# Two query panels and the transposed keys kept on chip for a layer's second tile, with a ring of 8 gathered rows

### Which function is being tuned?

```python
def _peer_ffn(h, w_q, sub_keys, u, v):          # h (1, 256, 1024), w_q (1024, 2048)
    qh = (ht @ w_q).reshape(T, 8, 2, 128)
    s = jnp.einsum('thcd,hcnd->thcn', qh, sub_keys)      # sub_keys (8, 2, 128, 128)
    s_a, i_a = lax.top_k(s[:, :, 0], 16)
    s_b, i_b = lax.top_k(s[:, :, 1], 16)
    # the 16 best of the 256 sums s_a + s_b give idx and, by a softmax, gate
    act = jax.nn.gelu(jnp.einsum('td,thkd->thk', hb, u[ib]), approximate=False)
    return jnp.einsum('thk,thkd->td', gb * act, v[ib])

for layer in range(4):
    x = x + mixer[layer % 3](rmsnorm(x))
    x = x + _peer_ffn(rmsnorm(x), w_q[layer], keys[layer], u[layer], v[layer])
```

### Which lines change?

The first two of a layer's four query panels go into a buffer `held` of their own and are loaded for the first tile only. The keys are loaded and transposed for the first tile only, and the transposed keys lie in a buffer `keyst` of their own. To make room the ring has 8 slots in place of 16, `acc` is gone (VectorE's sums are added in `x` itself, and a copy of `x` at beat 20 goes away), and `one` shares the place of `cand`. A held panel waits for no slot of `wring`, only for the second tile's use of the layer before.

```diff
-RING = 16
+RING = 8
...
-ACC_AT = 20
...
-        out += [("keys", j), ("score_q", j)]
+        out += [("score_q", j)] if t else [("keys", j), ("score_q", j)]
...
+HELD = 2
+def is_held(name):
+    return name[1] == "query" and name[2] < HELD
+
 W_ORDER = [(turn, *name) for turn in range(TURNS) for name in panels_of(turn)]
-W_N = {name: (n % 2, n // 2) for n, name in enumerate(W_ORDER)}
+W_SLOTS = [name for name in W_ORDER if not is_held(name)]
+W_N = {name: (n % 2, n // 2) for n, name in enumerate(W_SLOTS)}
...
-        fg = sb("fg", [P, 9728])
+        fg = sb("fg", [P, 9216])
+        held = sb("held", [P, HELD, KT * PANEL])
-        acc = sb("acc", [P, D])
-        one_ = sb("one", [P, 2, TOPK, TOPK])
+        one_ = cand_
+        keyst = sb("keyst", [P, 2 * D])
...
-        KEYST = cut(4096, 2048).rearrange("p (c n) -> p c n", c=16)
+        KEYST = keyst[:, :].rearrange("p (c n) -> p c n", c=16)
...
-            for n, name in enumerate(W_ORDER):
+            n = -1
+            for name in W_ORDER:
+                if is_held(name):
+                    turn, _, j = name
+                    if turn % TILES:
+                        continue
+                    if turn:
+                        ps, use = PP_N[turn - 1, "query", j]
+                        sp.wait_ge(pp_full[ps], use + 1)
+                    src = A["pk_w_q"][turn // TILES].rearrange("(k p) (n c) -> n p k c", p=P, c=PANEL)[j]
+                    sp.dma_start(held[:, j, :].rearrange("p (k c) -> p k c", k=KT), src).then_inc(held_in[j], 16)
+                    continue
+                n += 1
...
-                    r = beat % RING
+                    r = place(turn, beat)          # (turn * BEATS + beat) % RING
...
             def weight(name, kt=4):
 
+                if is_held(name):
+                    pe.wait_ge(held_in[name[2]], 16 * (name[0] // TILES) + 16)
+                    return held[:, name[2], :].rearrange("p (k c) -> p k c", k=kt)
...
-                    turn_to((T, "keys", j), [KEYS[:, 4 * j + i, :] for i in range(4)])
+                    if T % TILES == 0:
+                        if j == 0:
+                            pe.wait_ge(keys_in, due(keys_in, 16))
+                        turn_to((T, "keys", j), [KEYS[:, 4 * j + i, :] for i in range(4)])
...
-                act.dma_start(KEYS, A["pk_keys"][l].rearrange("h c n d -> n (h c) d")).then_inc(keys_in, 16)
+                if T % TILES == 0:
+                    act.dma_start(KEYS, A["pk_keys"][l].rearrange("h c n d -> n (h c) d")).then_inc(keys_in, 16)
...
-                if beat == ACC_AT:
-                    dve.tensor_copy(acc[:, :], x[:, t, :]).then_inc(vd_used, 1)
...
-                    dve.scalar_tensor_tensor(acc[:, :], ring[:, r, :], act_v[:, t, n:n + 1], acc[:, :],
+                    dve.scalar_tensor_tensor(x[:, t, :], ring[:, r, :], act_v[:, t, n:n + 1], x[:, t, :],
                                              ALU.mult, ALU.add).then_inc(vd_used, 1)
...
-                dve.tensor_tensor(x[:, t, :], VA[:, :], acc[:, :], ALU.add).then_inc(x_done, 1)
+                dve.tensor_tensor(x[:, t, :], VA[:, :], x[:, t, :], ALU.add).then_inc(x_done, 1)
```

More of the change, by code:

```diff
@@ L135, in sums_done @@
 def sums_done(turn, n):
-    return turn * (1 + SLOTS // 4) + 1 + n // 4 + 1
+    return turn * (SLOTS // 4) + n // 4 + 1
 def products_done(turn, n):
@@ L147, in landed, with place @@
     return 16 * ((turn * BEATS + beat) // RING + 1)
+def place(turn, beat):
+    return (turn * BEATS + beat) % RING
 HG_ORDER = (2, 3, 0, 1, 4, 5, 6, 7)
@@ L398, in trunk @@
         half_used = sem("half_used")
+        held_in = [sem(f"held_in{j}") for j in range(HELD)]
         pp_full = [sem(f"pp_full{s}") for s in range(2)]
@@ L518, in source @@
                 return w_o.rearrange("(h k p) c -> h p k c", p=P, k=4)[rest[0]]
-            for n, name in enumerate(W_ORDER):
+            n = -1
[11 more added lines that the diff above has]
+                n += 1
                 slot, _ = W_N[name]
                 if n >= 2:
-                    whole = released_by(W_ORDER[n - 2])
+                    whole = released_by(W_SLOTS[n - 2])
                     if whole is None:
-                        sp.wait_ge(half_used, used[W_ORDER[n - 2]])
+                        sp.wait_ge(half_used, used[W_SLOTS[n - 2]])
                     else:
@@ L596, in background @@
                 done = products_done(turn, n)
-                pe.wait_ge(land[beat % RING], landed(turn, beat))
+                pe.wait_ge(land[place(turn, beat)], landed(turn, beat))
                 pe.wait_ge(diag_ready, done)
@@ L600, in background @@
                     last = pe.matmul(VA[:, c * PANEL:(c + 1) * PANEL], diag[:, (done - 1) % DIAGS, :],
-                                     ring[:, beat % RING, c * PANEL:(c + 1) * PANEL], start=(n == 0),
+                                     ring[:, place(turn, beat), c * PANEL:(c + 1) * PANEL], start=(n == 0),
                                      stop=(n == SLOTS - 2), skip_group_check=True)
@@ L879, in queries @@
                     panel((T, "query", j), B["query", j], True)
-                    if j == 0:
-                        pe.wait_ge(keys_in, due(keys_in, 16))
-                    turn_to((T, "keys", j), [KEYS[:, 4 * j + i, :] for i in range(4)])
+                    if T % TILES == 0:
+                        if j == 0:
+                            pe.wait_ge(keys_in, due(keys_in, 16))
+                        turn_to((T, "keys", j), [KEYS[:, 4 * j + i, :] for i in range(4)])
                     at(B["score_q", j])
                     taken_pp(T, "query", j)
-                    taken_tp(T, "keys", j)
+                    if T % TILES == 0:
+                        taken_tp(T, "keys", j)
                     slot, use = TP_N[T, "score_q", j]
@@ L1134, in queries @@
                         exponents(T, 0)
-                    at(B["query", j] + 3)
-                    to_features((T, "keys", j), KEYST[:, quads, :])
+                    if T % TILES == 0:
+                        at(B["query", j] + 3)
+                        to_features((T, "keys", j), KEYST[:, quads, :])
                     at(B["query_take", j])
@@ L1208, in background @@
                 phase, n = ORDER[beat]
-                r = beat % RING
+                r = place(turn, beat)
                 if phase == 0:
@@ L1218, in background @@
                     dve.wait_ge(w_ready, turn * HEADS + n // TOPK + 1)
-                    dve.wait_ge(vd_used, sums_done(turn, n) - 1)
-                    dve.scalar_tensor_tensor(acc[:, :], ring[:, r, :], act_v[:, t, n:n + 1], acc[:, :],
+                    if sums_done(turn, n) > 1:
+                        dve.wait_ge(vd_used, sums_done(turn, n) - 1)
+                    dve.scalar_tensor_tensor(x[:, t, :], ring[:, r, :], act_v[:, t, n:n + 1], x[:, t, :],
                                              ALU.mult, ALU.add).then_inc(vd_used, 1)
```

### What did one profiled run look like?

The page is one execution under the profiler, slowest core; times in us unless marked ns, Lnnn a source line. Parts: engine busy times, 40 slices in busy tenths (PEclk is TensorE's granted clock), DMA queues, the critical chain, the costliest instruction groups (busy, mean ns, idle before and its releaser), DMA issues.

```text
span 3449.8 us, 29414 instructions
## 1 busy us (share of the span) xinstructions
PE 2696.5 (78%) x9449; PEld 1463.9 (42%) x9449; DVE 2411.8 (70%) x5053; ACT 699.0 (20%) x1430; POOL 2042.5 (59%) x2062
## 2 busy tenths in 40 slices
PE   6868788777887888787887888878778787894657
PEld 5553444334533345543354433544335543451222
DVE  4488855976769776684566845668867588579764
ACT  2121311222112222111112111112222122221111
POOL 0056756557565675745657456564675647667776
PEclk9889999789988999899988899998989899997899
DMA  6499999999999999999999999999999999999999
GB/s 215 174 406 409 409 399 408 409 406 409 400 403 409 403 405 401 408 409 408 402 397 409 406 404 408 392 409 406 395 398 406 409 408 401 400 379 410 373 407 378
DMA packets 387031, 1353.23 MB, mean 392 GB/s; under 512 B 35344, under 2 KB 35584, under 8 KB 386880
## 3 DMA queue, kind: packets, MB, share of 16 engines
q0 software_dynamic: 295280, 1074.26, 78.7%
q1 hardware_dynamic: 85648, 262.22, 19.6%
q10 hardware_dynamic: 5952, 14.88, 1.3%
HBM read 1350.17 MB, written 1.05 MB: 392 GB/s over the span
## 4 chain that ended last, share of the span: by engine, by line
DMA 46%; PE 22%; DVE 16%; POOL 10%; issue 5%; ACT 0%; DVEq 0%; SPq 0%; POOLq 0%; PEldq 0%
DMA ring<-in_pk_v,idx 34%; PE VA L600 12%; DMA ring<-in_pk_u,idx 10%; POOL ring L579 10%; DVE ring L1214 6%; PE PP L661 3%; PE PP L712 2%; PE PP L682 2%; PE PP L667 1%; DMA wring<-in_pk_w_q 1%; DVE acc L1220 1%; DMA wring<-in_hg_w_in 1%; DVE nidx L1483 1%; DVE small L1483 1%; PE PP L688 1%
## 5 line engine op out<-in xcount | busy, mean ns | idle before, releaser
L600 PE MATMUL VA<-ring,diag 128*128 128x512 f32 x3072 | 1571.7, 653 | 550.1 <-DMA ring<-in_pk_v,idx 525.3
L1214 DVE CUSTOM_DVE_ANT_0 ring<-ring,HP 128x1024 f32<-128x1024 f32 x1024 | 1230.7, 1218 | 614.5 <-DMA ring<-in_pk_u,idx 600.2
L579 POOL DMA_INDIRECT ring<-in_pk_v,idx x1024 | 1019.2, 995 | 795.3 <-PE VA L600 445.7
L579 POOL DMA_INDIRECT ring<-in_pk_u,idx x1024 | 1017.4, 994 | 599.1 <-issue 251.9
L600 PEld LDWEIGHTS VA<-ring,diag 128*128 128x128 f32 x3072 | 590.8, 204 | 1368.6 <-DMA ring<-in_pk_v,idx 728.0
L1220 DVE SCALAR_TENSOR_TENSOR acc<-ring,act_v,acc 128x1024 f32<-128x1024 f32 x256 | 328.8, 1284 | 244.4 <-DMA ring<-in_pk_v,idx 237.8
L936 ACT ACTIVATE diag<-ident,act_v 128x128 f32<-128x128 f32 x768 | 282.2, 395 | 1012.8 <-PE VA L600 838.8
L682 PE MATMUL PP<-wring,hT 128*128 128x512 f32 x704 | 326.2, 618 | 17.9 <-DMA wring<-in_at_w_in 15.3
L661 PEld LDWEIGHTS PP<-hT,wring 128*128 128x128 f32 x2048 | 239.9, 194 | 34.7 <-issue 22.2
L661 PE MATMUL PP<-hT,wring 128*128 128x128 f32 x2048 | 241.0, 277 | 7.2 <-DMA wring<-in_pk_w_q 4.1
L688 PE MATMUL PP<-hT,wring 128*128 128x128 f32 x1536 | 200.7, 298 | 49.9 <-DMA wring<-in_hg_w_in 31.9
(11 more groups left out here) (206 smaller groups left out, 1684.7 us busy)
## 6 DMA issues: line engine op xcount, KB each, us to landing
wring<-in_hg_w_in SPq DMA_DIRECT2D x32, 2048.0 KB, 14.4
wring<-in_pk_w_q SPq DMA_DIRECT2D x32, 2048.0 KB, 19.7
wring<-in_rt_w_in SPq DMA_DIRECT2D x24, 2048.0 KB, 14.1
wring<-in_at_w_in SPq DMA_DIRECT2D x18, 2048.0 KB, 15.1
wring<-in_hg_w_out SPq DMA_DIRECT2D x8, 2048.0 KB, 14.0
ring<-in_pk_u,idx POOLq DMA_INDIRECT x1024, 17.5
ring<-in_pk_v,idx POOLq DMA_INDIRECT x1024, 17.9
wring<-in_rt_w_out SPq DMA_DIRECT2D x8, 2048.0 KB, 14.3
```

Of the source, the lines that this page charges most:

```text
L579: pool.indirect_dma_start(ring[:, r, :], None, src, bass.IndirectOffsetOnAxis(ap=idx[:, turn % TILES, n:n + 1], axis=0), element_offset=tu ...
L600: last = pe.matmul(VA[:, c * PANEL:(c + 1) * PANEL], diag[:, (done - 1) % DIAGS, :], ring[:, beat % RING, c * PANEL:(c + 1) * PANEL], star ...
L1214: dve.tensor_tensor_reduce(ring[:, r, :], ring[:, r, :], HP[:, :], 1.0, 0.0, ALU.mult, ALU.add, act_v[:, t, n:n + 1]).then_inc(u_used, 1)
```

### What were the times without the change?

| | |
|---|---|
| median of 3 runs | 3449.14 us (3448.94 to 3452.71) |
| the profiled execution | 3451.63 us, span 3449.8 us |
| PE busy | 2696.5 us (78%) |
| PEld busy | 1463.9 us (42%) |
| DVE busy | 2411.8 us (70%) |
| ACT busy | 699.0 us (20%) |
| POOL busy | 2042.5 us (59%) |
| DMA | 1353.23 MB, mean 392 GB/s |
| chain of waits | DMA 46%, PE 22%, DVE 16%, POOL 10%, issue 5% |

### What was predicted before the run?

The DMA engines were taken to bound the kernel: 3449 us less 51 us for 21 MB saved is 3398 us, plus 120 us of stalls from the halved ring is 3518 us. Predicted 3515 us, range 3405 to 3680 us.

### Did it help?

Slower: a run takes 1.9% more time than it did.

| | before | after |
|---|---|---|
| median | 3450.76 us (4 runs, 3448.94 to 3452.71) | 3519.91 us (4 runs, 3504.89 to 3526.97) |
| ratio | | 1.0194, 95% interval 1.0166 to 1.0221 |
| profiled execution, span | 3451.63 us, 3449.8 us | 3524.61 us, 3522.8 us |
| PE, DVE, POOL busy | 78%, 70%, 59% | 78%, 68%, 58% |
| DMA | 1353.23 MB, mean 392 GB/s | 1332.24 MB, mean 378 GB/s |

What follows compares the result with a forecast made beforehand.

Steps and rivals of the forecast that it cites:

- The DMA engines bound the kernel, and 21 MB at 409 GB/s are 51 us, all on the path: Loads of query panels and keys in four second tiles: 21 MB fewer, 51 us saved, 3398 us if the engines stay full.
- With half the ring the DMA queue runs down; some 120 us: Gathers through the ring: eight slots can't hold 10.5 in flight plus 5.5 landed or waiting; stalls add 120 us.
- weights in flight: Weight panels being loaded during the stalls: they hide whatever stall time exceeds the 120 us counted.
- Most of GpSimd's issues wait, during VectorE's key routing, for a row that VectorE has not read: In each of 32 key routings, most of the six gathers issued 1.25 us apart would wait for the unread row.
- 120 stalls of about 1 us: At key, pair and row routing and TensorE's foreground chunks: some 120 stalls, each draining the queue about 1 us, 120 us.
- The way to the other side: Weight panels fill gaps, most stalls stay under 10 us of outstanding rows; saving arrives bar 10 us: about 3408 us; faster 0.25.

### Why was the prediction right in direction and size, and wrong in what stalls?

**Main cause.** The change made the kernel 69 us slower (3450.8 to 3519.9 us) because a ring of 8 gathered rows keeps too few gathers outstanding to keep the DMA engines, the kernel's limit, supplied. Cutting the ring from 16 to 8 in the kernel before, with nothing else changed, cost 93 us (3542.5 us). The saved loads are worth 51.2 us with 16 slots: the changed kernel with 16 slots, its second tiles using panels already loaded in place of the held ones, took 3398.5 us (and with 12 slots 3408.9 us, 10 us more). Of that 51.2 us some 28 are lost again beside the ring of 8, mostly because the held panels are loaded too early to fill gaps. So 121 us lie between 3398.5 us and the changed kernel.

**"The DMA engines bound the kernel, and 21 MB at 409 GB/s are 51 us, all on the path": right.** 51.2 us were measured, and 1332.24 MB against 1353.23 MB read.

**"With half the ring the DMA queue runs down; some 120 us": right in size for the whole, in part by luck, with two things in it that were not told apart.** The ring alone cost 93 us. Some 18 of the other 28 us come from how the change times its loads. The held panels wait for no slot, so a first tile's four query panels are all issued before the query stage, where three of the four used to go out; over two stretches of 20 us in that stage of the second turn the changed kernel moves 311 and 311 GB/s, the kernel before with a ring of 8 363 and 403, and the kernel before 402 and 409. With the panels issued no earlier than in the old order, and nothing else changed, the changed kernel took 3502.3 us, those 18 us less. The prediction counted on weights in flight to hide part of the stalls and did not see that the change takes them away from the stage that needs them. The remaining 10 us are within the noise and are not explained by a run.

**"Most of GpSimd's issues wait, during VectorE's key routing, for a row that VectorE has not read": wrong, the step that failed.** In the changed kernel's trace GpSimd issues five gathers at 1.24 us steps through such a block (1350.1 to 1355.1 us), as it did before, and over 31 such blocks it starts 103 gathers (100 before). What did come true is that the engines lack work in some of these blocks: in 6 us of steady issue within this one, after a pause of about 3 us for TensorE in both kernels, they move 277 GB/s, and 390 before. Over all 31 it is 367 against 403 GB/s, some 17 us in 191 (an estimate), a small part of the 121. Cutting the blocks gave little back. Doing every routing step in two halves gave back only 10 us (3509.4 us), at the edge of the noise. Cutting TensorE's foreground products into pieces of 2.4 us gave nothing back (3532.6 us), and both cuts together gave 3524.4 us, though the longest waits of GpSimd shrank from 7.7 and 7.9 us to 4.8 and 6.1 us. What the traces show in its place: GpSimd's pauses are of the same kind in both kernels (for TensorE 239 of them before and 266 after, for VectorE's dot products 248 and 299; 1.4 us on average and 7.9 us at most in both). By an estimate from median landing times, with 16 slots some 10.5 gathers are in flight on average, 13 us of transfers at 1.28 us each (512 KB at 409 GB/s), which is more than the longest pause; with 8 slots it is 4.0, or 5 us, which is less. The rest of the slots, 5.5 of 16 and 4.0 of 8, is landed or waits to be issued, so some 6.5 of the 8 slots given up came out of what was in flight.

**"120 stalls of about 1 us": a guess that met the total by luck.** The DMA engines' time that no packet accounts for rose by 78 us (7 to 85), but gather packets, of the same bytes, also took 50 us more, which the prediction didn't have as a term. At 16 slots with the same saving they took 2717 us of the engines' time (80.0% of 3396.6), with 12 slots also 2717 us (79.8% of 3404.3), with 8 slots 2765 us, so this comes with the shortest queue alone. Why a packet takes longer there was not tested.

**What holds the slots: open in its shares.** Halving the columns of VectorE's dot products gave 30 us back (3490.4 us), halving TensorE's part as well 53 us (3467.1 us), with TensorE's granted clock fallen to 0.78. So the time of use of a row matters, but the 121 us were not brought back by it. Nor does the trace single out the pauses. Count the moments with fewer than 16 packets under way, weighted by the share that is missing, from 300 us to 70 us before the end: 11 us before, 72 us in the changed kernel. Of these, 17 us stand in GpSimd's pauses and 55 us while it issues gather after gather, which is also three quarters of the time; 60 us stand while no weight panel is in flight, which is 61% of the time. Whether a faster issue than GpSimd's 1.24 us per gather would was not tried.

**The way to the other side (3408 us, weights fill the gaps): it did not happen**, but it names the right effect, the loss of which is most of the 28 us above.

The Trainium skill, "DMA: Bandwidth & Descriptors", section "Queues, rings and completion order", says that each DMA engine takes turns between the queues it has work for, packet by packet. The traces fit that: when the gathers outstanding fell from about 10.5 to 4.0, the gathers' median landing fell from 17.5 to 7.1 us, while that of the mixers' weight panels on the other queue stayed at 14.4 and 14.2 us. By that rule a panel in flight can fill the engines' time when gathers run short.

### What carries over to other kernels?

Where DMA is the limit, a buffer's depth is worth what it holds in flight, not its slot count: multiply issues by their median landing time, divide by the span, and compare the slots left with those the engines hold. Here 6.7 in flight out of 12 slots cost 10 us against 16 slots, and 4.0 out of 8 cost 93 us (121 us together with loads that went out early), so the last slots given up are by far the dearest, and memory for saved loads should be taken from a ring only above that knee. Depths between 8 and 12 were not run. And a load that stays on chip or goes out early is missed where it used to fill gaps: look at the rate by stage, not only at the bytes.

### What did the runs show of the hardware that was not expected?

- The busy tenths of the DMA engines read 9 in nearly every slice at 392 and at 378 GB/s alike; the GB/s row and the queues' shares show the loss, the digits don't.
- The same 295280 gather packets took 2715 us of the engines' time with 16 slots and 2765 us with 8; beside the saved loads it was 2717 us with 16 slots and with 12.
- With shorter products TensorE's mean granted clock fell from 0.89 to 0.78. Products of 256 columns took 378 ns at the shortest and 507 ns on average, those of 512 columns 592 ns and 669 ns.
